# Another order of roundings and activations in a two-block transformer kernel, and head norms moved into the scores

**Profile.** How to read it: one execution, slowest core, us unless ns; L and a number is a source line. 1 busy time by engine, 2 the same in 40 slices (tenths; PEclk the granted TensorE clock), 3 DMA queues, 4 the chain that set the end, 5 groups by cost and what they waited for, 6 DMA issues and landing times.

```text
span 1089.4 us, 19093 instructions
## 1 busy us (share of the span) xinstructions
PE 1063.6 (98%) x7174; PEld 972.2 (89%) x7174; DVE 760.6 (70%) x885; ACT 582.7 (53%) x805; POOL 198.6 (18%) x224
## 2 busy tenths in 40 slices
PE   7999999999989999999999999999999999999998
PEld 6999999999868887899888888999999998888887
DVE  4478975756878886557788866585665777887554
ACT  4455588635555554347644445455555455444443
POOL 3001101205222221014222231010000142222210
PEclk8999999999989999999999999999999999999999
DMA  7635355664756654675666626764444457665463
GB/s 227 196 105 167 99 176 191 219 205 139 191 147 186 184 153 129 186 239 166 194 192 187 180 85 198 220 213 154 155 155 159 157 150 201 187 190 151 125 194 109
DMA packets 289745, 186.93 MB, mean 172 GB/s; under 512 B 6703, under 2 KB 286326, under 8 KB 289686
## 3 DMA queue, kind: packets, MB, share of 16 engines
q1 hardware_dynamic: 289566, 186.02, 57.4%
q10 hardware_dynamic: 120, 0.09, 0.0%
HBM read 184.94 MB, written 1.08 MB: 171 GB/s over the span
## 4 chain that ended last, share of the span: by engine, by line
PE 81%; DVE 7%; ACT 5%; issue 3%; DMA 2%; POOL 1%; SPq 0%; ACTq 0%; DVEq 0%
PE psum L1697 31%; PE psum L1734 17%; PE psum L1698 16%; PE psum L1690 3%; PE psum L1692 3%; PE psum L1691 3%; DVE wl L1167 2%; ACT wh L537 2%; PE psum L1793 1%; PE psum L1801 1%; PE psum L1794 1%; PE psum L1795 1%; PE psum L1979 1%; PE psum L1760 1%; DMA raw<-in_w_mix_in 1%
## 5 line engine op out<-in xcount | busy, mean ns | idle before, releaser
L1167 DVE TENSOR_TENSOR wl<-raw,wh 128x2048 fp32r<-128x2048 f32 (+3 forms) x211 | 421.4, 2002 | 150.5 <-ACT wh L537 147.9
L1697 PE MATMUL psum<-xx,wh 128*128 128x512 f32 x1072 | 376.2, 395 | 5.3 <-DVE wl L1167 3.4
L537 ACT ACTIVATE wh<-raw 128x2048 fp32r<-128x2048 f32 (+3 forms) x212 | 335.5, 1588 | 69.8 <-PE psum L1692 31.7
L1698 PE MATMUL psum<-xx,wl 128*128 128x256 f32 x1072 | 300.1, 280 | 0.0
L1697 PEld LDWEIGHTS psum<-xx,wh 128*128 128x128 f32 x1072 | 202.0, 188 | 52.0 <-DVE wl L1167 4.0
L1698 PEld LDWEIGHTS psum<-xx,wl 128*128 128x128 f32 x1072 | 203.4, 190 | 0.1
L1697 PE MATMUL psum<-hx,wh 128*128 128x512 f32 x556 | 198.6, 401 | 4.4 <-DVE wl L1167 4.4
L1698 PE MATMUL psum<-hx,wl 128*128 128x256 f32 x556 | 156.7, 282 | 0.0
L1734 PE MATMUL psum<-xx,wh 128*128 128x256 f32 x800 | 148.9, 288 | 1.6 <-DVE wl L1167 1.6
L1697 PEld LDWEIGHTS psum<-hx,wh 128*128 128x128 f32 x556 | 105.2, 189 | 31.1 <-DVE wl L1167 5.6
L1734 PEld LDWEIGHTS psum<-xx,wh 128*128 128x128 f32 x800 | 126.4, 194 | 3.4 <-DVE wl L1167 1.8
(11 more groups left out here) (258 smaller groups left out, 1350.4 us busy)
## 6 DMA issues: line engine op xcount, KB each, us to landing
raw<-in_ffn_w_in SPq DMA_DIRECT2D x88, 512.0 KB
raw<-in_w_in SPq DMA_DIRECT2D x24, 1024.0 KB
raw<-in_w_up SPq DMA_DIRECT2D x48, 512.0 KB
raw<-in_w_mix_in SPq DMA_DIRECT2D x20, 1024.0 KB
raw<-in_ffn_w_out SPq DMA_DIRECT2D x32, 448.0 KB
raw<-in_w_down SPq DMA_DIRECT2D x24, 512.0 KB
raw<-in_ffn_w_out SPq DMA_DIRECT2D x16, 512.0 KB
raw<-in_w_attn_br SPq DMA_DIRECT2D x4, 1024.0 KB
```

What stands on the lines that cost most here:

```text
L537: act.activation(wh[:, u % RING, 0:w], raw[:, u % RING, 0:w], ACT.Copy).then_inc(rounded, 1)
L1167: dve.tensor_tensor(wl[:, s, 0:w], raw[:, s, 0:w], wh[:, s, 0:w].bitcast(F32), ALU.subtract).then_inc(rest, 1)
L1697: mm(ps, w, both.rearrange("p h t -> p (h t)"), start=first, stop=False)
L1698: return mm(ps[:, 0:T], wl[:, slot, w0:w0 + P], both[:, 0, :], start=False, stop=last)
```

**Starting point.**

- median of 3 runs (lowest, highest): 1086.37 us (1084.81, 1088.42)
- the profiled execution: 1091.5 us
- its span in the profile: 1089.4 us
- TensorE (PE) busy: 1063.6 us, 98%
- VectorE (DVE) busy: 760.6 us, 70%
- ScalarE (ACT) busy: 582.7 us, 53%
- GpSimd (POOL) busy: 198.6 us, 18%
- DMA, mean: 172 GB/s

**Task.**

```python
qh = _rmsnorm(q.reshape(b, s, 8, 128), q_norm)      # a root for every token and head
kh = _rmsnorm(k.reshape(b, s, 2, 128), k_norm)
logits = einsum(qh, kh[selected]) * 128 ** -0.5 + bias
ua = _causal_dwconv(lru_x, conv_w, conv_b)           # feeds the gates of the recurrence
up = rms_norm(x, ffn_norm) @ w_up
x = x + (gelu(_causal_dwconv(up[..., :3072])) * up[..., 3072:]) @ w_down
x = x + 0.5 * swiglu_ffn(rms_norm(x, ffn1_norm), ffn1_w_in, ffn1_w_out)
proj = rms_norm(x, mix_norm) @ w_mix_in              # q_a, k_a, v_a, q_b, ...
```

**Modification.**

- Mixer 1, attention: the queries stay raw. Their inverse roots are kept per token in `qinv` and are multiplied in where the scores are read, one head at a time; both gains and 128^-0.5 go into the keys (`kgain`). Four of the five spreads of mixer 1 are dropped, with their diagonals and norms.
- Mixer 1, convolution: GpSimd's split of the convolved input goes to ScalarE (the high part) and VectorE (the rest).
- The exponentials and logarithm for the recurrence's constants are computed earlier.
- Up 1: `round_unit` of unit 5 stands ahead of the activations of units 0 and 1.
- Up 1, 2, 3: the last unit of the loop also rounds the third unit of the down projection that follows, which was rounded after the loop.
- Mixer 2: the third unit (half of `KA`) also starts from unscaled input, and is scaled by VectorE when it is read.

```diff
-               ("QA", 2), ("KA", 2), ...
+               ("QA", 3), ("KA", 1), ...
@@ ScalarE, mixer 1
             evac(2, by_half(vals[:, 1024:1536]), backwards(bank(2)[:, :]))
+            ... (cvec: Exp, Ln, Copy; lam: Exp; gsub: moved here from behind gate_raw(0))
+            def query_root(n):
+                act.wait_ge(hstat, n + 1)
+                act.activation(qinv[:, 4 * n - 4:4 * n], o_bank[:, 0:4], ACT.Sqrt, bias=eps[:, :], scale=1.0 / P).then_inc(hroot, 1)
+            def split_conv(m):
+                act.wait_ge(read_d, READ_BY["D"][group(U[f"LX{m}"]) + 1])
+                act.activation(hh[:, 2 * m:2 * m + 2, :], conv[:, 2 * m:2 * m + 2, :], ACT.Copy).then_inc(conv_high, 1)
                 qk_raw(n, 4 + n, page_q[:, 2 * n - 2:2 * n, :].rearrange("p a t -> p (a t)"))
-                head_root(n - 1, o_bank, 4)
+                query_root(n - 1)
                 exps(1 + e)
+                if e:
+                    split_conv(e - 1)
             round_unit(18)
+            split_conv(3)
@@ ScalarE, ffn_up
                 if n == 1:
                     copy_low(0)
                     round_unit(U[name] + 3)
                     norm_high(1)
                     preload(func)
                     copy_low(1)
                     round_unit(U[name] + 4)
+                    first_tap_of(0)
+                    copy_low(2)
+                    round_unit(U[name] + 5)
+                    for r in (1, 2):
+                        activate(r - 1)
+                        first_tap_of(r)
                 else:
                     preload(func)
-                for r in range(3):
-                    one(r, begun=n == 1 and r < 2)
+                    for r in range(3):
+                        one(r)
                 ...
                 for r in range(3 * loops, n_hidden):
-                    one(r, more=r < n_hidden - 1)
+                    one(r)
                 activate(n_hidden - 1)
@@ ScalarE, ffn_down
-                for r in range(3):
+                for r in range(1, 3):
                     round_unit(U[name] + r + 2)
@@ GpSimd
-            for m in range(4):
-                pool.wait_ge(read_d, READ_BY["D"][group(U[f"LX{m}"]) + 1])
-                split(hh[:, 2 * m:2 * m + 2, :], hl[:, 2 * m:2 * m + 2, :], conv[:, 2 * m:2 * m + 2, :])
@@ VectorE, mixer 1
+            gains_ready = mark(dve.tensor_scalar(kgain[:, :], param("k_norm"), param("q_norm"), P ** -0.5, ALU.mult, ALU.mult))
-            head_norm(0, kt1[:, :], param("k_norm"))
+            head_norm(0, kt1[:, :], kgain[:, :])
-            head_diag(1, root[:, :])            ... and (2), (3), (4)
-            q_norm(1)                           ... and (2), (3), (4)
+                if a < 6:
+                    for n, h in enumerate(heads):
+                        ins = dve.scalar_tensor_tensor(out=dst[:, n, :], in0=raw_scores[:, n, :], scalar=qinv[:, 2 * h + i:2 * h + i + 1],
+                                                       in1=bias[:, n, :], op0=ALU.mult, op1=ALU.add)
+            def conv_rest(m):
+                dve.wait_ge(conv_high, m + 1)
+                part = slice(2 * m, 2 * m + 2)
+                dve.tensor_tensor(hl[:, part, :], conv[:, part, :], hh[:, part, :].bitcast(F32), ALU.subtract).then_inc(conv_low, 1)
             conv4(0)
             rest_unit(12)
-            q_norm(4)
+            dve.wait_ge(hroot, 5)
+            need(mark(dve.reciprocal(qinv[:, :], qinv[:, :])))
             ...
             for e in range(4):
+                if e > 1:
+                    o_low(e - 2)
                 rest_unit(14 + e)
                 logits(2 + e)
-                if e > 1:
-                    o_low(e - 2)
                 if e % 2:
                     conv4(2 + e // 2)
                 probs(1 + e)
+                if e > 1:
+                    conv_rest(e - 2)
+            o_low(2)
             rest_unit(18)
-            o_low(2)
+            conv_rest(2)
             probs(5)
+            conv_rest(3)
@@ VectorE, ffn_up and ffn_down
-                    one(r, more=r < n_hidden - 1)
+                    one(r)
                 product(n_hidden - 1)
                 with dve.Fori(0, 2) as c3:
                     for s in range(3):
-                        for r in range(3):
-                            rest_unit(U[name] + 3 * s + r + 2, c3 * 3)
+                        for r in range(2):
+                            rest_unit(U[name] + 3 * s + r + 3, c3 * 3)
                         add(s, x[:, at, :], c3)
                         ...
+                        rest_unit(U[name] + 3 * s + 5, c3 * 3)
@@ VectorE, mixer 2
-            for e in range(2):
+            for e in range(3):
                 g = group(U["QA"]) + e
                 dve.wait_ge(mm_done, g + 1)
+                if e == 1:
+                    rest_unit(U["QA"] + 3)
@@ TensorE
             for n in range(1, 4):
                 pair(6 + n)
-                head_spread(n, root[:, :])
                 qk_stat(n + 1)
             pair(10)
-            head_spread(4, root[:, :])
             pair(11)
-            pe.wait_ge(hnorm, 5)
+            pe.wait_ge(hnorm, 1)
+            pe.wait_ge(read_a, READ_BY["A"][group(U["Q"] + 3) + 1])
-                    pe.wait_ge(lo_done, LO["CONV"] + t // 2 + 1)
+                    pe.wait_ge(conv_low, t // 2 + 1)
                 elif e == 2:
-                    third(u, 4)
+                    pair(u, parts=unscaled(4))
+                elif e == 3:
+                    first_normed(u, 4)
```

More of the change, by code:

```diff
@@ L48 @@
                ("UP1", H1), ("DN1", 24), ("PR", 1), ("PG", 4), ("UP2", H2), ("DN2", 24),
-               ("QA", 2), ("KA", 2), ("VA", 2), ("QB", 2), ("KB", 2), ("VB", 2), ("GA'", 4), ("GB'", 4),
+               ("QA", 3), ("KA", 1), ("VA", 2), ("QB", 2), ("KB", 2), ("VB", 2), ("GA'", 4), ("GB'", 4),
                ("BA", 2), ("BB", 2), ("WO2", 4), ("UP3", H2), ("DN3", 24)]
@@ L91 @@
 LO, _at = {}, 0
-for _name, _n in [("N0", POOL_LOWS), ("CONV", 4), ("Y0", 2), ("Y1", 2), ("MRG1", 4), ("N1", POOL_LOWS), ("H1", H1), ("P", 1),
+for _name, _n in [("N0", POOL_LOWS), ("Y0", 2), ("Y1", 2), ("MRG1", 4), ("N1", POOL_LOWS), ("H1", H1), ("P", 1),
                   ("N2", POOL_LOWS), ("H2", H2), ("N4", POOL_LOWS), ("MRG2", 4), ("H3", H2)]:
@@ L222, in build @@
         hrms = sb("hrms", [P, 8])
+        qinv = sb("qinv", [P, 16])
+        kgain = sb("kgain", [P, 1])
         table = sb("table", [8, 2, REL])
@@ L307, in build @@
         last_add = sem("last_add")
+        conv_high, conv_low = sem("conv_high"), sem("conv_low")
         last_tap, taps, act_done = sem("last_tap"), sem("taps"), sem("act_done")
@@ L614, in _ @@
             evac(2, by_half(vals[:, 1024:1536]), backwards(bank(2)[:, :]))
+            c = COLUMN["lru_lambda"]
+            act.wait_ge(prm_ready, 1)
+            act.activation(cvec[:, 0, :], prm[:, c:c + 8], ACT.Exp, scale=-1.0).then_inc(act_seq, 1)
+            act.wait_ge(lam_ready, 1)
+            act.activation(lam[:, 2:4], lam[:, 0:2], ACT.Exp).then_inc(act_seq, 1)
+            act.wait_ge(act_seq, 1)
+            act.activation(cvec[:, 1, :], cvec[:, 0, :], ACT.Ln, bias=1.0).then_inc(act_seq, 1)
+            act.wait_ge(act_seq, 3)
+            act.activation(cvec[:, 2, :], cvec[:, 1, :], ACT.Copy, scale=-4.0).then_inc(act_seq, 1)
+            act.activation(gsub[:, :], param("subln_g_2"), ACT.Copy, scale=-0.8).then_inc(act_seq, 1)
             def qk_raw(n, g, dst):
@@ L627, in head_root @@
                 act.wait_ge(hstat, n + 1)
-                if n:
-                    act.wait_ge(hdiag, n)
+                if n == 5:
+                    act.wait_ge(hdiag, 1)
                 act.activation(hrms[:, 0:w], bank[:, 0:w], ACT.Sqrt, bias=eps[:, :], scale=1.0 / P).then_inc(hroot, 1)
+            def query_root(n):
+                act.wait_ge(hstat, n + 1)
+                act.activation(qinv[:, 4 * n - 4:4 * n], o_bank[:, 0:4], ACT.Sqrt, bias=eps[:, :], scale=1.0 / P).then_inc(hroot, 1)
             def relu(n):
@@ L661, in o_high @@
                 else:
-                    act.wait_ge(hnorm, 6 if t == 12 else 7)
+                    act.wait_ge(hnorm, 2 if t == 12 else 3)
                 act.activation(hh[part, tiles, tok], src, ACT.Copy).then_inc(oh_done, 1)
@@ L692, in _ @@
                 qk_raw(n, 4 + n, page_q[:, 2 * n - 2:2 * n, :].rearrange("p a t -> p (a t)"))
-                head_root(n - 1, o_bank, 4)
+                query_root(n - 1)
             round_unit(11)
             first_tap(0)
-            head_root(4, o_bank, 4)
+            query_root(4)
             round_unit(12)
             gate_raw(0)
[L700 to L710, removed]
             round_unit(13)
@@ L770, in _ @@
             lru_tanhs(0, (2, 3))
-            act.wait_ge(act_seq, 3)
+            act.wait_ge(act_seq, 5)
             copy_turned(4)
@@ L877, in activate, with first_tap_of, one @@
                     act.activation(page_x[:, 2 * j, :], src, func).then_inc(act_done, 1)
```

(80 more changed lines are left out.)

**Predicted.** The prediction took TensorE to bound the kernel, busy in all but 25.8 us of the span. It summed 3.4 (spreads) + 4.5 (up 1) + 5.7 (down projections) - 2 (given back) = 11.6 us, so 1075 us, range 1068 to 1083.

**Outcome.** The kernel now needs 1.0% less time.

The changed kernel takes 1076.21 us (median of 5 runs, 1075.89 to 1077.44) against 1086.37 us (5 runs, 1083.81 to 1091.12): a ratio of 0.9897, 95% interval 0.9870 to 0.9924, which is 11.2 us (8 to 14). The profiled execution took 1075.92 us.

What follows compares the result with a forecast made beforehand.

Steps and rivals of the forecast that it cites:

- Work, 3.4 us for four spreads: Mixer 1: four spreads of query norms leave TensorE, 0.86 us each, 3.4 us less work.
- Giving back, 2 us because VectorE was busy 39.38 of 40 us: Mixer 1, from 110 to 150 us: VectorE, nearly full, gains work and loses some; net 2 us counted against the gain.
- new work on a nearly full engine: VectorE in mixer 1 gains the convolution's rests and six scores cut into heads, some 5 us.
- the relief it expected for the rests: Mixer 1: VectorE's own rests fall from 3.39 to 2.28 us when GpSimd no longer splits the convolution beside them.
- Up 1, 4.5 us: Unit 5's rounding ahead of activations: about 2 us less wait, plus some of the half clock's loss back; 4.5 us in all.
- the 2.9 us: Loss to half clock behind up 1's wait before the change; some of it should come back.
- Down projections, 5.7 us: Starts of the down projections: three waits, 4.4 us, should go, with 1.3 us of clock behind the first.
- Mixer 2, 0: Third unit from unscaled input: same matmuls, no wait seen that it would end, so 0.
- The predicted 11.6 us: Whole kernel: net gain, 3.4 + 4.5 + 5.7 - 2 us.

**Why the prediction came out: 1075 us predicted, 1076.2 us measured.**

The main cause of the gain is that TensorE no longer waits for weights to be split: 2.2 us less of it in up 1 and 4.4 us less at the starts of the three down projections. With it goes the lower clock behind the first of those three, 1.5 us. Mixer 1 is some 3.4 us shorter: TensorE has 3.4 us less work there, and of its waits about as much goes as comes. That is 11.5 us in all, beside 11.2 us measured; the clock behind the wait left in up 1 and the pace of the matmuls, which varied from trace to trace, are not in this sum. Put in alone, the new order in the down projections made 0.9929 of the time of before, the new order in up 1 0.9958, mixer 1 0.9982 (an interval that holds 1), and the keys of mixer 2 0.9994.

- **Work, 3.4 us for four spreads: right.** From the head sums to the recurrence's gates the trace is 4.9 us shorter: four times 0.86 us, and waits of 0.6 and 0.4 us for diagonals and outputs that went as well and that the prediction did not count; some 0.5 us were not traced further. Nothing but the edits of mixer 1 is needed for it.
- **Giving back, 2 us because VectorE was busy 39.38 of 40 us: the size was near, the cause was wrong.** The prediction charged VectorE with new work on a nearly full engine, less the relief it expected for the rests from GpSimd's leaving. That relief was right, and larger than its sum allowed: VectorE is busy 34.97 of 40 us. The rests of whole units in that stretch, before and after (line, count, busy us, mean ns):

```profile
L1167 DVE TENSOR_TENSOR wl<-raw,wh 128x2048 fp32r<-128x2048 f32 x4 | 12.4, 3107 | 0.0
```

```profile
L1189 DVE TENSOR_TENSOR wl<-raw,wh 128x2048 fp32r<-128x2048 f32 x4 | 9.1, 2282 | 0.0
```

  Three of the four rests before began while GpSimd was at its subtraction for the convolution, and took 3.37 to 3.39 us; the fourth met no work of GpSimd and took 2.28 us. One of the three (start us, us):

```profile
117.08 1.63 POOL L1072 TENSOR_TENSOR hx<-page_x,hx 128x512 fp32r<-128x512 f32 x1
117.47 3.39 DVE L1167 TENSOR_TENSOR wl<-raw,wh 128x2048 fp32r<-128x2048 f32 x1
```

  The Trainium skill, "SBUF — State Buffer", "SBUF: two separate sides", tells of a port pair that VectorE and GpSimd hold in turn, each for a whole instruction; the traces agree, as this rest is 1.11 us longer, about the 1.24 us that GpSimd's instruction still ran. What was given back, 1.4 us, came by the order of ScalarE's work: ScalarE now waits for VectorE's last convolution, splits it, and only then reaches the activations that free the banks of the gates. The row of its waits after, which has no counterpart before:

```profile
ACT hx L696 <- DVE page_x L1416: 3.2, 1, 3.2
```

  TensorE waits 1.2 us more at the gates for it, and 1.8 instead of 1.6 us at the product behind the recurrence. The step that failed is the one that put the price at VectorE's load: VectorE's busy time fell by 4.4 us in 40, and the 1.4 us came from where the split now stands in ScalarE's program, for which the prediction had no term.
- **Up 1, 4.5 us: 2 us of wait right, the clock not sure.** The wait shrank by 2.2 us. The clock fell to 0.50 behind the waits of before, and stayed up behind the remaining 2.6 us in the changed kernel's trace; but with the new order of up 1 alone, and with everything except the down projections, it fell behind the very same 2.6 us, for 3.4 us each time. With the old order it stayed low for 6.8 us in three traces and for 3.4 us in two. So the shorter wait may well cost less clock, but the 2.9 us in the two profiles are not all the change's to give. The Trainium skill, "TensorE: Matmul & The Clock Gate", part 1, "What's actually happening", says that what watches TensorE's activity runs freely and is not reset when a kernel starts; no run here shows it.
- **Down projections, 5.7 us: right in its terms, with one it did not have.** The waits of 2.2, 1.1 and 1.1 us went, and the clock at down 1 cost 1.5 us and not 1.3: it was at its lower level for 3.4 us, in which a pair of matmuls took 0.64 us instead of 0.353. In all five traces with that wait bare the clock fell, in the two without it and in the one where it was filled with other matmuls it did not. The Trainium skill, "TensorE: Matmul & The Clock Gate", Terms, puts the penalty at the throttled time times the share of the clock that is lost, which is 1.7 us here as an estimate; the trace shows a little less. The missing term is the pace of the matmuls. A pair takes 0.347 or 0.353 us for a whole stretch, and a break in the row of pairs can change it, even a very short one. Without a break the down projection kept the pace of the up projection ahead of it, in down 2 and down 3 of both kernels that have the new order. Down 1 kept it in the one with that order alone; in the changed kernel it went from 0.347 to 0.353 us at 415 us, behind two pairs of 0.39 and 0.46 us. With a break, down 3 was slow in five traces of six though up 3 was fast in all. So a start without a break fits the fast pace, but two traces against six do not show that it brings it. The pace gave about 1.0 us in down 3 of the profile (152 recorded pairs x 6.7 ns). At the start of mixer 2 the gain of down 2 seems given back, as TensorE waits there for 2.9 us and not 1.6 us. The chain of waits before and after (start us, us, what):

```profile
697.97 7.57 DMA raw<-in_w_mix_in
705.55 1.92 ACT wh L537
707.50 2.30 DVE wl L1167
```

```profile
683.69 8.79 DMA raw<-in_w_mix_in
692.50 1.92 ACT wh L540
694.44 2.30 DVE wl L1189
```

  The load of the first weights began 10.2 to 10.3 us before TensorE had done with down 2 in both, so it came earlier by as much as TensorE did; but it took 8.79 us and not 7.57. Over the eight traces it took 6.25 to 8.79 us and the wait was 0.7 to 2.9 us. With the new order of the down projections alone the load took 6.74 us and the wait was 0.7 us. So the longer wait goes with a longer load and not with the order; why that load took longest in the changed kernel's trace, the runs do not show. In the two profiles up 2 with down 2 is 1.0 us shorter.
- **Mixer 2, 0: right.** With the keys from unscaled input alone, mixer 2 took 184.0 us against 183.9 us, and the kernel 0.9994 of its time.
- **The sum.** The predicted 11.6 us met the measured 11.2 us partly by luck: it lacked the pace and 1.0 us of waits in mixer 1, had the wrong cause for what was given back there, and counted some 2.5 us of clock in up 1, while the lower level behind the new wait was gone in one trace and lasted 3.4 us in the two others. From the profiles alone one would read 15.3 us: -3.5 in mixer 1, -9.1 in up 1 and down 1, -1.0 in up 2 and down 2, -2.3 in up 3 and down 3, +0.5 ahead of them. The clock in up 1 and up 2, the pace, and the load ahead of mixer 2 are what differed there between traces of kernels that have the same code in that stage.

**What to carry to other kernels.**

Where an engine that is busy almost all the time stops for a moment, look in the in-order programs of its feeders for a preparation that stands behind work it does not need, and move it ahead: here two such moves and their aftermath were most of the gain. A price read from one profile holds for the waits, but the clock behind a wait, the pace of the matmuls and the length of a load have to be looked at in several executions before they are counted. A wait that is longer behind a change need not be the change's price: look first whether what it waits for began later or took longer. Work that leaves one engine can also speed up its neighbour (here rests of 2.28 us in place of 3.39), and the engine that takes it over may then set a new wait.

**What the runs showed of the hardware.**

- The same wait of 2.6 us was followed by the full clock in one trace and by the lower level in two.
- Pairs of the same matmuls took 0.347 or 0.353 us, steadily over a hundred pairs and more, at a granted clock of 1.00 in both cases, and changed at a break, idle or filled, once at two pairs of 0.39 and 0.46 us. Why there are two paces, the runs do not show.
- The rest of a whole unit on VectorE took 2.28 us alone and 3.37 to 3.39 us where it began during GpSimd's subtraction of 1.6 us.
- The load of the first weights of mixer 2 took 6.25 to 8.79 us in eight traces, and TensorE's wait for it followed.
- Over the eight traces the first head sums began between 47.8 and 59.1 us, a spread as wide as that of the timed runs of one kernel; what sets it was not tried.
